# New orders for five engines, new PSUM banks, and the first loads moved to one queue, in a hybrid decoder layer

## The edit

Three things change. The strings in `ORDER` for all five engines are other interleavings of the same steps (each thread keeps its own order), and `BANKS` follows the new TensorE order. On GpSimd the constants (an identity, a causal mask, ones) are made after the second weight load is issued instead of at the very start, and the wait of that load for the third part of x is gone. Parts 2 to 4 of the first chunk of x are loaded from GpSimd's queue behind the first weight; the first part stays in SyncE's queue, now ahead of the constants' load. The list of threads, the arithmetic and the amount of work are the same.

The diff, with the long strings cut to a line each (those of ScalarE, VectorE and GpSimd change in the same manner):

```diff
--- before.py
+++ after.py
@@ -319,59 +319,59 @@
 SILU = {n: s == "1" for n, s in enumerate("11110111111111111111111111111111111111111111111111111111111111111100111111111111111111111111011111111111111111111111111111111111111111111111111110111111111111111111111111111111")}
 ORDER = {
     "pe": (
-        "eeeeeeedeeeeeeeeeeeeeeeeeeeeeeeeeeeeeeeeeeeeeeeeeeeeeeeeeeeeeeeeeeeeeeeeeeeeeeeeeeeeeeeeeeeeeeeeeeeeeeeeeeeeeeeeedeeeeeeeeeeeeeeeeeeeeeeeeeegeeeeeeeeg"
...
+        "eeeeeeeedeeeeeeeeeeeeeeeeeeeeeeeeeeeeeeeeeeeeeleeeeeeeeeeeeeeeeeeeeeeeeeeeeeeeeeeeeeeeeeeeeeeeeeeeeeeeeeeeeeeeeedeeeeeeeeeeeeeeeeeeeeeeeeeeegeeeeeeggg"
...
     "sp": (
-        "gmmmmgmmmmggggmmmmgmemmeememmmmmmeemememememememmmm"
+        "gmmmmgmmmmggggmmmmgmememmeemmmmmememememmememeemmmm"
     ),
 }
 BANKS = (
-    "012345674012537604213567401235670421356740215367042153674021537645370612450763102453120475236147365024165073162045374163024761325470316470236751436126"
...
+    "012345674012537640213567041253764152370645123704651327014653270415623170456203514076251470351026347512046735014367014572306712540617532170645261307645"
...
 )
@@ -1439,13 +1439,6 @@
 
         def gpsimd(e):
             c = 0
-            e.memset(identf, 1.0).then_inc(g_set, 1)
-            e.wait_ge(g_set, 1)
-            e.affine_select(out=identf, in_=identf, pattern=[[-1, 128]], compare_op=ALU.is_equal, fill=0.0, base=0, channel_multiplier=1).then_inc(g_set, 1)
-            e.memset(cmask, 0.0).then_inc(g_set, 1)
-            e.wait_ge(g_set, 3)
-            e.affine_select(out=cmask, in_=cmask, pattern=[[-1, 128]], compare_op=ALU.is_ge, fill=NEG, base=0, channel_multiplier=1).then_inc(g_set, 1)
-            e.memset(onesf, 1.0).then_inc(g_set, 1)
             for step in PLAN["pool"]:
                 kind = step[0]
                 if kind == "lw":
@@ -1460,10 +1453,19 @@
                             e.wait_ge(p_w2, 10 * fo + o - 21)
                         else:
                             e.wait_ge(p_acc, 8 * fo + 8)
-                    if i == 1:
-                        e.wait_ge(d_x[2], 16)
                     if j < 22:
                         e.dma_start(out=fslot[i % FW_SLOTS], in_=up_d[k][:, 2048 * j:2048 * j + 2048]).then_inc(d_fw[i % FW_SLOTS], 16)
+                        if i == 0:
+                            for q in range(1, 4):
+                                e.dma_start(out=x_part(0, 0, 2 * q, 2), in_=x_d[:, 0, 1024 * q:1024 * q + 1024]).then_inc(d_x[q], 16)
+                        elif i == 1:
+                            e.memset(identf, 1.0).then_inc(g_set, 1)
+                            e.wait_ge(g_set, 1)
+                            e.affine_select(out=identf, in_=identf, pattern=[[-1, 128]], compare_op=ALU.is_equal, fill=0.0, base=0, channel_multiplier=1).then_inc(g_set, 1)
+                            e.memset(cmask, 0.0).then_inc(g_set, 1)
+                            e.wait_ge(g_set, 3)
+                            e.affine_select(out=cmask, in_=cmask, pattern=[[-1, 128]], compare_op=ALU.is_ge, fill=NEG, base=0, channel_multiplier=1).then_inc(g_set, 1)
+                            e.memset(onesf, 1.0).then_inc(g_set, 1)
                     else:
                         g = j - 22
                         e.dma_start(out=fslot[i % FW_SLOTS], in_=down_d[k][:, 2048 * g:2048 * g + 2048]).then_inc(d_fw[i % FW_SLOTS], 16)
@@ -1525,9 +1527,8 @@
                     op.then_inc(g_pool, 1)
 
         def sync(e):
+            e.dma_start(out=x_part(0, 0, 0, 2), in_=x_d[:, 0, 0:1024]).then_inc(d_x[0], 16)
             e.dma_start(out=cst, in_=cst_d).then_inc(d_cst, 16)
-            for i in range(4):
-                e.dma_start(out=x_part(0, 0, 2 * i, 2), in_=x_d[:, 0, 1024 * i:1024 * i + 1024]).then_inc(d_x[i], 16)
             e.dma_start(out=posi, in_=pos_d).then_inc(d_pos, 16)
             for step in PLAN["sp"]:
                 kind = step[0]
```

More of the change, by code:

```diff
@@ L321 @@
     "pe": (
-        "eeeeeeedeeeeeeeeeeeeeeeeeeeeeeeeeeeeeeeeeeeeeeeeeeeeeeeeeeeeeeeeeeeeeeeeeeeeeeeeeeeeeeeeeeeeeeeeeeeeeeeeeeeeeeeeedeeeeeeeeeeeeeeeeeeeeeeeeeegeeeeeeeeg"
-        "gggeeegeeegleeeeeaggeeejeejjeeaajgeheeeeeeleejjeeeeeeaaeeeeeehjeeekaeeeaeeeeeeedeoejheeebeeeeeeeaehekekeeleeebebeeeeeheeeeebeeeeeeeebekhoeeeeeeeebbeke"
-        "keeeeeeeleoheeeebeheeeeeehhekekeeeekegekeeeeeeeeeeggggeeeeoeeeeeggeeaggjeejejjeeeejjgegjjeaeeejeeeaejjegeeeeegjeeejjeeeaeeaieieejhjeeaeeaejjeegeeleeee"
-        "eijiijjaeiijeieeejheeiiekiiejhikiihiikjhekiehleeijieeiiiihjkiieejiiijiieeeoieejhkijikkjhiheeieiikhiikhbleeekeheebebeekeeeehbeekebheedeeokehhekebbeekkh"
@@ new lines @@
+        "egeeeeeeeeeeeeaggeeeeeggejjaeaejheeeegjeeeeejjeleakeeeaeehjeeeeeeoeaeeeaeeeeeeeeeeeeejheeeebaekeekeeeeedblbeeeehheeeeeeeebeeeeeeebeeeeekeehheeeeebebke"
+        "eeeeehoekeheleeeeeeebeeekeeeekkeeeehegeeekoeeeeeeggggeeeeeeeeeeeggaoeggjeeejjejeejjeegejjegaejeeajjeeeeeeeeeejjjegeeagjeeaeeeeeeeihjeeeaeeajejeieeglie"
+        "eeejaeijeieijeiihjeeiiijeeihkikjhiikjhieeeekihjekiiieileieiihjiiijjiiiiejhekekieehjeiikhiiihjkieeiehkoebileeeeebbeeeeeekhhedekbbeeeheekekeeehhkeebebhk"
+        "eeekoelkeehhheebekekheeeeehekgeehkeekheeeekheggggeeeeekeekeoeggaeegejjgjjeeeeejeeeajjejjegegeejjeoaeeejgeeejgeeejjeeeeeeaejaeeeejjeieeeaejajjeeejeeeie"
@@ new lines @@
+        "eeejjedeiaeeegeiejjieliieljjieiihjeeeiieijjeiiheeeiejjheieiiiekjekehekjjeehiiijhiekeiihjeekkhiiihjekieeejhkelkelejhjeoieeehhjeeekekeejekeheieeeejhkeek"
+        "iehhekeejjeekheeekeeeieieeehjeieeeeeekheeekieheileeleoeeieeekehheekeeeieeeebeekehheeeeeekekbeeekeeeeebeeehheeeeeeeebeeeekhbekheeeeeehhkeeeeekeeebkelbo"
+        "leeeheeedeeeeekhhekeeeeeehebkeeeekheekeeeeeheeekhhkeeeheeeeekeeeeeekhhekegekeekeeeeeggggeeoeeeeeeaggeeegejjeejaejjgjjjeeeegejgjjaeejjggjeeeeejjeaajcce"
+        "ejeaaeeeejeecccjceecjjecccecejjeeccejeijjceeiaecjejeejegjejlelcjjeiheieeiejjiheieijiieeeeejjeieeeeejeejhjeikeejeeeejeehjkiekheijhkeehjekeejkjehejekhji"
@@ L334 @@
+        "jekjkheihekhjehjkleejjeklkeeeeeeehjiehejiehjekeeeeoekkheheejhieekikeeehehkihkihhkijkikhbjhkhkbbdkkllhjhhbbeekeeehkeeeheeekbeebekheeeeeekeehhekeeeceeoe"
+        "eeekebeehhekeeceekceeeeeheeekeeechekeeeecheeeeeeeehcekeeecekeeeceeehekeeeceeekeehhecleeelcehkekeehhekeceekhkeockhceeeeeehcekehheekecekhhekeecehhekkcck"
+        "ekhcekehcceekeeecocieeeiieieeieeeeieeeeiiiiiiiiiieeeeeeeedeeeeeeeeeeeeeeeeeeeeeeeeeeeeeeeeeeeeeeeeeeeeeeeeeeeeeeeeeeeeeeeeeeeeeeeeeeeeeeeeeeeeeeeeeeee"
         "eeeeeeeeeeeeeeeeeeeeeeeeeeeeeeeeeeee"
@@ L336 @@
     "act": (
-        "dddddddddEEEEEEdEEdEEddEEEdEEddEEdEEEEEgggdgggggggEgggEgEEalgEgEjjjEjdjdajdjajhgdEEEjjflEjadfjaddEjfEhfEadEafjfEodfhEjEEjbhEEbfflbEfhffabfbhofbbohgglg"
-        "ghgghghggEEEgbgggEoEgagEjjjjEjjjEjgjjjjjjajjEjjEajjjffjgEjEjfjEjfjjEaaffijjjfEhjajjEjEagjlffijEjjjajjifijjfEjEfjihifhijfihjihjjhEijfEjlifijhjijfijfjji"
-        "iffojjhfjjdjjhhdddhddhbflfhbbfdfdbhfbhfodhfbhbhhlhgggbgghggghEoghhhEEgggghdEEgEagjjEjdjojjjEjjjdjjEjgajaddjjEjgjjjjjEjjEdjajdjdjaEjfjfjEjdjjgEEfjjjfjE"
@@ L340 @@
[L340 to L343, removed]
+        "dddddddddEEEEdEdEEEEddEEEdEEEdlEdEEEdEEEdggggggggggEEgEgggaEgEEgEjjjajdajjEdhgjEjddjjdEjjaEahEljfffjadfEEdaofEdEEfhjjfEbEadEbbfEhlfEhfbfbffhfhbbhlgggo"
@@ new lines @@
+        "ghgggbghgEEoEggggEgaEgEjEjojjjjjjEjjgjjjjajjjjEjaEjjfjEfjjjEEgafjfjjaEjfjfEjjfEhijjaajjEgflfijEafjfjjjjEiifEfijhjjijhjihjfijhEjjjihiElfifihjijfjijfjii"
+        "jjhjfhjfjfddhdjhdjohdddbfflbbfdfhbhfbfhfdhhbbhlohhggghgghgggEhghEbhhEggggEdoEgadEgjjjjjjdjjjEEjajjjjjEgjdjjjjajEjjjdjEgjoEjjjdfEfjdEajajEfjjijfjajdEjj"
+        "jaEfjjfjEjfjdjjEjiaEjgjjjliiljjEfijjfEhjjifijfhjjjifjjfjijihjhjjjjfhijijhjijjhihijjhjjhlljjojhjfjijhfhjjfhfjhjhhjjhEdEjjffEjdhdfjEEdhhEllofdEEhfhEfEfE"
+        "bhdEhfEbfEbEEhfhEbEdhhdEbEhhEbElolbdhhhgghghhhhggbghgghhgEggEggEaEoEggEjjjjjjjajjjjEjjjjgjjjjEjjajjgjjjEjjjajajEjjjcajajEfjfjEcjcfjfEjjccjfjcfjjjfjcEj"
@@ L344 @@
+        "jijjjjEcjjajjjjEjjjgljjjEljijhfijjfjjihEjfjifEjEjijfjjjEjjjjEhjfjjjfhjjhijhjjjhjjjhjjjhjjjjijhjhhjjjjhjjlfjjflhjjhjjfjhfjohhdjfddfhjdhhfhhdhjdhbjjdhdh"
+        "bbjdhljhbljbhEhEEhfhEbbEfEhEhcEboEhhEfEcfEhEhEhEcfEfEhfcEEEhchhEllcEhhhhhohcchhhhchhcchcchccocdddddddddEEEEEEEEEEEEEEEEEEEEEE"
     ),
     "dve": (
-        "nndndnndnfnnddddgEeEEegEeEeEegggggEeEgeEgedgEeeEggeEEegEdedgeEeEdgEeddgeEgEeedggEEeeEeeggeeneengennnnggggegnenggggggeggggeegggggeaeajajggjjefejdjajdae"
-        "jaffdhejedefajaeaedjdhkfeadeajjeffefafjhjebjfefefnenebhfekenhnbnffnhfkfbeegnehheegggnggheghgggggggegkegegggeggeaajgjejgjajjjejjjjjgjjjeejjgjffajejjaaj"
@@ L348 @@
[L348 to L351, removed]
@@ L352 @@
-        "fcjjejejgfjjacjcjegfcjjcajjejcfajjefjcjjjjejjfjjifjjjjejijjfjfcjeijijiijhfjhjeeiijjjjijjifejejijjjjjjfeijejjfhhjfjhjejjhjjifjjhjihjjjjhjejjjhjjhjehjfj"
-        "hjfijkjjhfihjejhiejijfehjdjjidhehjfjhhiifhidhdfhjhfiihhbdddnnnbhnnnnnhkehhjbjjhfeefhhebheceefeheehecfhceefhEeechfheefhfkeeceehchehehehhhehhhcechhhhhhk"
-        "eeiiiiiieiiiiiiiieiiinindiinnidnddiniinndddEeEeEEeEeeEEeEeEeEeeEeEEeeEeEeEEeeEeEeEeEEeeeeeeeeee"
```

(31 more changed lines are left out.)

## The computation

```python
def reference(x, positions, ...):
    topk = min(TOPK_MAX, S // 4)                     # 256
    cos, sin = rope_tables(positions, HEAD_DIM)
    x = x + 0.5 * swiglu(rms_norm(x, ffn1_norm), ffn1_w1, ffn1_w3, ffn1_w2)
    z = rms_norm(x, mix_norm) @ w_in
    q, k, v, qi, ki, wi, u, g_attn, g_pool = jnp.split(z, SPLIT_POINTS, axis=-1)
    ...
    y_attn = dsa_attention(q, k, v, qi, ki, wi, topk)   # each query: top 256 causal keys by index score
    y_pool = multiscale_pool(u, pool_w, pool_b, pool_scale)
    merged = (jax.nn.sigmoid(g_attn) * (y_attn @ proj_attn)
              + jax.nn.sigmoid(g_pool) * (y_pool @ proj_pool))
    x = x + merged @ w_out
    x = x + 0.5 * swiglu(rms_norm(x, ffn2_norm), ffn2_w1, ffn2_w3, ffn2_w2)
    return x
```

## The kernel as it stood

| what | us |
|---|---|
| time, median of 3 runs (lowest 1463.89) | 1464.91 |
| the profiled execution's own time | 1464.01 |
| its span on the slowest core | 1462.4 |
| spans of the eight cores | 1450.9 to 1462.4 |
| TensorE (PE) busy | 1408.5 (96%) |
| VectorE (DVE) busy | 977.1 (67%) |
| ScalarE (ACT) busy | 866.1 (59%) |
| GpSimd (POOL) busy | 286.0 (20%) |

### Profiler output for the unedited kernel

One profiled execution on the slowest core, in us unless ns is written; L12 is line 12 of the kernel. 1 busy time (PEld: TensorE's weight loads), 2 busy tenths in 40 slices (PEclk: granted clock), 3 DMA queues, 4 the chain that ended last, 5 costly groups with the idle time before them and its releaser, 6 DMA issues.

```text
span 1462.4 us, 26758 instructions; the slowest of 8 cores (1450.9 to 1462.4 us)
## 1 busy us (share of the span) xinstructions
PE 1408.5 (96%) x7800; PEld 632.6 (43%) x7800; DVE 977.1 (67%) x1772; ACT 866.1 (59%) x1513; POOL 286.0 (20%) x472
## 2 busy tenths in 40 slices
PE   5999799999999999999999999999999899999999
PEld 2444344444444444444444444444444344444444
DVE  4764485568877687988874356989898635226651
ACT  3222177446877766888786754688989677332210
POOL 1112122412211321221111231121111321110110
PEclk9999899999999999999999999999999999999999
DMA  8999899997878887779998898678885598996997
GB/s 161 185 171 182 155 175 159 152 204 141 143 122 147 153 154 164 121 125 144 174 199 143 141 158 157 103 126 144 143 166 125 90 154 138 171 170 138 152 152 164
DMA packets 63211, 221.74 MB, mean 152 GB/s; under 512 B 7136, under 2 KB 7392, under 8 KB 63072
## 3 DMA queue, kind: packets, MB, share of 16 engines
q0 software_dynamic: 53424, 186.34, 78.5%
q1 hardware_dynamic: 9648, 33.70, 6.9%
HBM read 389.55 MB, written 16.78 MB: 278 GB/s over the span
## 4 chain that ended last, share of the span: by engine, by line
PE 84%; DMA 5%; ACT 3%; DVE 3%; issue 3%; POOL 1%; DVEq 0%; SPq 0%; ACTq 0%; POOLq 0%
PE pp L625 19%; PE pp L637 19%; PE pp L653 17%; PE pp L798 8%; DMA fw<-ffn_up 4%; PE pp L820 4%; PE pp L695 3%; PE pp L833 3%; PE pp L741 2%; PE pp L763 2%; PE pp L722 2%; PE pp L777 2%; PE pp L674 1%; DMA xs<-x 1%; ACT maskb L969 1%
## 5 line engine op out<-in xcount | busy, mean ns | idle before, releaser
L625 PE MATMUL pp<-hT,fw 128*128 128x512 bf16 x1408 | 346.9, 383 | 26.3 <-DMA fw<-ffn_up 26.2
L637 PE MATMUL pp<-hT,fw 128*128 128x512 bf16 x1408 | 342.4, 380 | 0.0
L653 PE MATMUL pp<-gT,fw 128*128 128x512 bf16 x1408 | 327.3, 379 | 1.5 <-DMA fw<-ffn_down 0.9
L625 PEld LDWEIGHTS pp<-hT,fw 128*128 128x128 bf16 x1408 | 132.0, 98 | 190.6 <-issue 49.8
L960 ACT ACTIVATE R<-pp,wabs 128x512 f32<-128x512 f32 (+3 forms) x304 | 182.6, 636 | 45.5 <-PE pp L742 31.5
L637 PEld LDWEIGHTS pp<-hT,fw 128*128 128x128 bf16 x1408 | 133.6, 98 | 161.8 <-issue 13.4
L653 PEld LDWEIGHTS pp<-gT,fw 128*128 128x128 bf16 x1408 | 130.2, 98 | 160.9 <-issue 20.1
L1466 POOL DMA_DIRECT2D fw<-ffn_up x176 | 96.1, 546 | 502.3 <-PE pp L637 402.1
L1297 DVE SCALAR_TENSOR_TENSOR sc<-R,wsgn,sc 128x512 f32<-128x512 f32 (+3 forms) x266 | 177.5, 681 | 10.7 <-ACT R L960 6.2
L1134 DVE SCALAR_TENSOR_TENSOR gT<-th,pp 128x512 bf16<-128x512 f32 x128 | 87.0, 683 | 69.1 <-ACT th L886 46.9
L1394 DVE TENSOR_TENSOR E<-E,mT 128x1024 bf16<-128x1024 bf16 x136 | 93.3, 691 | 50.9 <-ACT E L993 50.6
(11 more groups left out here) (198 smaller groups left out, 1827.4 us busy)
## 6 DMA issues: line engine op xcount, KB each, us to landing
fw<-ffn_up POOLq DMA_DIRECT2D x176, 512.0 KB, 8.3
fw<-ffn_down POOLq DMA_DIRECT2D x88, 512.0 KB, 8.0
mw<-mix_w POOLq DMA_DIRECT2D x46, 512.0 KB, 9.8
mw<-mix_w POOLq DMA_DIRECT2D x56, 384.0 KB, 7.3
xs<-x SPq DMA_DIRECT2D x32, 512.0 KB, 9.4
x<-xs SPq DMA_DIRECT2D x16, 512.0 KB, 9.0
out<-xs SPq DMA_DIRECT2D x15, 512.0 KB, 7.4
mw<-mix_w POOLq DMA_DIRECT2D x4, 400.0 KB, 9.3
```

The costliest lines, as they stand in the source:

```text
L625: mm = e.matmul(bank(b), lhsT=wv[:, c, :], rhs=hT[:, c, :], start=c == 0, stop=c == 7)
L637: mm = e.matmul(bank(b), lhsT=wv[:, c, :], rhs=hT[:, c, :], start=c == 0, stop=c == 7)
L653: mm = e.matmul(bank(b), lhsT=fslot[i % FW_SLOTS][:, q % 16 * 128:q % 16 * 128 + 128], rhs=gT[:, f, :], start=f == 0, stop=f == 21)
```

## Measured

The kernel now needs 0.95% less time.

The changed kernel takes 1450.5 us (median of 4 runs), beside 1464.4 us for the kernel before: the ratio is 0.9905, with a 95% interval of 0.9892 to 0.9918. That is 13.9 us less, where 3.5 us less was forecast, and just under the low end of the range (1452 us). The profiled execution took 1450.16 us.

The account below looks back on a forecast made before the run. The prediction took TensorE to bound the kernel, busy for 1408.5 of 1462.4 us. From 1464.9 us it took 1.5 us for the front and 2 us for the orders, giving 1461.4; it predicted 1461 us, range 1452 to 1471.

Parts of the forecast that it names:

- What bounds the kernel, and the ceiling: Outside the first microseconds TensorE bounds the kernel, busy 1408.5 of 1462.4 us; orders and banks can give back at most 54 us.
- The front: First loads: first matmul at about 9 us instead of 15.36, second weight column about 2.3 us earlier, 1.5 us kept.
- The orders: New engine orders do the same instructions and only move gaps; expected to win some 2 us, uncertain by 5 either way.
- about 12 us of other small waits: TensorE's small waits, apart from the front and the first keys, in which the orders were expected to win some 2 us.
- The first keys: Largest gap beside the front, TensorE busy 14.70 of 20 us; the change was said to leave that chain's length alone.
- The clock: Danger: a new wait at a chunk's seam idles TensorE and drops its clock; two such places cost 10 to 12 us.

## Looking back

### Why the prediction was wrong

The prediction gave 1461 us, with 1452 to 1471 as its range; the kernel took 1450.5. The main cause of the 13.9 us is the new orders with their banks. With them alone, in the old front (the old order of the first loads) and with three table steps of VectorE moved back behind its work on x, the kernel took 0.9914 (0.9899 to 0.9929) of the time before, where the whole change takes 0.9905 (0.9892 to 0.9918). (Without that move, in the old front, they gave 7.6 us in the mean of cores 4 to 7, with a first matmul at 18.26 us, where it was at 15.36.) With the new front (the new order of the first loads, the constants made later) alone it took 0.9992 (0.9974 to 1.0011).

- **What bounds the kernel, and the ceiling.** TensorE busy for 1408.5 us, at most 54 us of idle time to win. That held: it is busy for 1407.1 us after, and the gain is idle time and time at the lower clock.
- **The front: first matmul at 9 us, second column 2.3 us earlier, 1.5 us kept.** The mechanism was right in part, the sizes were not. The first matmul starts at 13.36 us, for two reasons. The weight and the first part of x were to land at some 8 us; the weight landed at 10.4. And the new order of VectorE puts a table step first that waits for the positions until 10.87 us, and with it the steps on x; with the old order of VectorE and the new front the first matmul started at 11.39 us. The second column starts 0.5 us earlier in the mean of the cores. Most of an early start is paid back in the first block, as the prediction said: with the front alone the first matmul started 4 us earlier, and 0.9 us of it was left at 109 us. In the whole change nothing is left there: by then TensorE is 19.1 us behind what its work takes at full clock, before 18.8, so the 1.5 us were not won. That a table step comes first in VectorE's string could be read in the change beside the load order.
- **The orders: 2 us, give or take 5.** This is the term that failed; the runs give 12.6 us for it. It was sized as a small share of "about 12 us of other small waits", with the first keys left out. No row shows the 12 us: on the slowest core before, TensorE's waits other than for up weights and the keys add up to some 19 us. Compared at points where TensorE has the same amount of work behind it, the cores won 4.1 us at the first keys, 1.0 behind them, 3.3 from 481 to 585 us, and 1.9 from 1052 to 1160 us. From 481 to 585 us what went away was waiting for PSUM banks (3.4 us, the same on six cores, after the change none).
- **The first keys: "the change neither shortens that chain nor lengthens it by its form".** The chain was not shortened; it even got longer (11.9 to 16.3 us on core 4). But that is no reason for the gap to stay. The wait at the end of a chain is its length less the work that the order puts beside it. Before there were 12 matmuls beside it and a wait of 3.9 us on core 4, after there are 60 and none. One TensorE step moved behind 12 more matmuls in the old order (24 beside the chain) made the kernel 3.2 us faster (ratio 0.9978, 0.9967 to 0.9989). The largest gap beside the front was thus just what an order can fill, and the prediction took it out of the sum. The change has its price there too: the key projection now waits 3.7 us for its input, while the later waits for up weights fell from 7.9 to 3.2 us (means of six cores over the whole kernel).
- **The clock.** The prediction used the clock of 0.69 only as a danger. It was also a part of the gain: the time at 1.2 GHz ahead of 250 us fell from 10.7 to 5.5 us per core, worth at most 2.6 us.
- **The slowest core.** The metric fell by more than the mean of the cores (14.1 and 11.4 us in the profiled executions), as the spread of the spans went from 11.5 to 6.1 us. The prediction had no term for it. Apart from the very first wait, waits for up weights on the slowest core fell from 10.8 us (core 4) to 4.7 (core 5); what made the cores more alike was not tested.

What stays open: what the order and what the banks do, each for itself, since no run changed one without the other; from 481 to 585 us it is waits for banks that went, at the last scores waits for inputs (4.1 to 1.4 us on core 4). That the late part is worth something is shown: with the new orders up to 850 us and the old ones behind it the kernel took 2.4 us more than with the new orders throughout, with about 1.4 either way. And with the three table steps moved back the new orders won 5.0 us more than as they are, both in the old front, of which the earlier second column (2.7 us) is only a part.

### What to carry to other kernels

When only the order changes, take the gaps of the bounding engine one by one and ask how much work stands between the start of the chain and the step that needs it; a long chain is no reason for the gap to stay. In a kernel whose bounding engine has little idle time, the few stages with a low busy share or a low granted clock are where an order can win, and with the gap some of the time at the lower clock goes too. For the short waits ask whether the step waits for its input or for its PSUM bank. Read the first letters of each engine's order against the order of the loads, and compare two orders at equal work, since the same clock time holds different work.

### What the runs showed of the hardware

A small load can land late. In the changed kernel (core 5) the positions, 8 KB issued at 1.96 us on SyncE's queue, landed 8.8 us later, while the 128 KB ahead of them in that queue took 3.9 us:

```profile
cst_sb<-cst SPq DMA_DIRECT2D x1, 128.0 KB, 3.9
sc<-pos SPq DMA_DIRECT2D x1, 8.0 KB, 8.8
```

The DMA records show where the time went. The 8 KB went as 128 packets of 64 bytes, each busy for 0.024 us, and they lie spread from 4.70 to 10.12 us, while GpSimd's queue moved 212 packets of 4 KB, of 0.32 us each. In the kernel before (core 4) the same 128 packets lie between 13.66 and 15.57 us, and only 13 packets of GpSimd's queue end in that time, beside 66 of the last parts of x, which stand ahead in the same queue as the positions. By the Trainium skill (DMA: Bandwidth & Descriptors, Queues, rings and completion order) each DMA engine takes turns between the queues it has work for, a packet at a time. The spread of the small packets among the large ones agrees with that; no run varied the size of the load or what the other queue held.

The same program on two occasions can differ by more than the change: the kernel before took 1458.0 us in the mean of cores 4 to 7 in one group of runs and 1464.1 us in the other, at clocks of 0.99 both times. Gains are therefore differences within a group.
